# The last two output-projection weight tiles in plain float32, and the last 512 KB of w_out moved behind the last gate tile as two column halves

### Which function is being tuned?

```python
mod = jax.nn.silu(c) @ w_ada + b_ada                 # (1, 6144)
shift, scale, gate = jnp.split(mod, 3, axis=-1)
u = x * (1 + scale[:, None, :]) + shift[:, None, :]
h = u @ w_in
...                                                  # pooling and attention branches, merged
merged = g_pool * (y_pool @ w_pool_up) + g_attn * (y_attn @ w_attn_up)
out = merged @ w_out                                 # w_out is 2048 x 2048
return _layernorm(DEEPNORM_ALPHA * x + gate[:, None, :] * out, ln_g, ln_b)
```

### What was edited?

The stream's last places become: mod 45, ("out", 3, 2), mod 46, the first 512 KB of ("out", 3, 3), mod 47 in two parts, and then the last 512 KB of ("out", 3, 3) as two transfers of 256 KB, one for each half of 256 columns (its columns are reordered on the host). Both ("out", 3, 2) and ("out", 3, 3) are multiplied in plain float32. The fourth chunk of the projection is accumulated in two PSUM banks, 256 columns each, so all its products work on 256 columns instead of 512. ScalarE now copies the last gate rows from PSUM, and VectorE reads the projection from PSUM.

```diff
-WHOLE = ("out", 3, 3)
+WHOLE = (("out", 3, 2), ("out", 3, 3))
+FRONT = TILE // 2
...
-STREAM += [("mod", _n) for _n in range(2 * NK + len(GATE_AFTER), 3 * NK)]
+for _n in range(2):
+    STREAM.insert(len(STREAM) - 2 + _n, ("mod", 3 * NK - 3 + _n))
+STREAM.append(("mod", 3 * NK - 1))
...
+        def last_bank(h):
+            return ps[:, 3 + h, 0:HALF]
+        def half_cols(h):
+            return slice(FRONT + h * 2 * HALF, FRONT + (h + 1) * 2 * HALF)
...  SyncE
-                if tile == ("mod", 3 * NK - 1):
+                if tile == ("w", NW - 1):
+                    sp.dma_start(raw[:, n % RAW, 0:FRONT], w_stream[:, n, 0:FRONT]).then_inc(landed[n % RAW], 16)
+                elif tile == ("mod", 3 * NK - 1):
                     for i in range(LAST_PARTS):
                         sp.dma_start(raw[:, n % RAW, part_cols(i)], w_stream[:, n, part_cols(i)]
                                      ).then_inc(part_landed[i], 16)
+                    w = SLOT_OF["w", NW - 1]
+                    for h in range(2):
+                        sp.dma_start(raw[:, w % RAW, half_cols(h)], w_stream[:, w, half_cols(h)]
+                                     ).then_inc(half_landed[h], 16)
...  ScalarE
-            act.wait_ge(w_used, used("out", 3, 3))
-            nc.scalar.copy(last_out, ps[:, 3]).then_inc(out_copied, 1)
+            for h in range(2):
+                act.wait_ge(row_done, 4 + h)
+                nc.scalar.copy(gate_row[:, OUT_COLS[3 + h]], ps[:, 7 - h, 0:HALF]).then_inc(row_copied, 1)
...  VectorE, gated(n), for the two halves
-                    dve.wait_ge(out_copied, 1)
-                    dve.wait_ge(row_done, n + 1)
-                    product, row = last_out[:, (n - 3) * HALF:(n - 2) * HALF], ps[:, 10 - n, 0:HALF]
+                    dve.wait_ge(half_done, n - 2)
+                    product = last_bank(n - 3)
...  VectorE, after the last weight tile's turn
+            mod_column(3 * NK - 3)
             gated(2)
             residual(2)
             statistics(2)
-            for n in range(2 * NK + len(GATE_AFTER), 3 * NK - 1):
-                mod_column(n)
+            mod_column(3 * NK - 2)
             last_mod_column()
...  TensorE, the plain float32 tiles
-                    pe.wait_ge(m_raw_made, 1)
-                    for kk in range(KT):
-                        ins = nc.tensor.matmul(ps[:, bank], m_raw[:, kk * P:(kk + 1) * P],
-                                               raw[:, slot(("w", m)), blocks[kk]], start=False, stop=kk == KT - 1)
+                    pe.wait_ge(m_raw_made, quarter - 1)
+                    at = (quarter - 2) * NB
+                    for kk in range(KT // 2 if last else KT):
+                        for h in range(2):
+                            ins = nc.tensor.matmul(last_bank(h), m_raw[:, at + kk * P:at + (kk + 1) * P],
+                                                   raw[:, slot(("w", m)), half_of(kk, h)], start=False, stop=False)
                     ins.then_inc(w_used, 1)
                     continue
...  TensorE, ("out", 3, 0) and ("out", 3, 1)
+                if (stage, chunk) == ("out", 3):
+                    pe.wait_ge(m_lo, 4)
+                    for kk in range(KT):
+                        k = quarter * KT + kk
+                        for h in range(2):
+                            product_hi(last_bank(h), stationary[:, 0, k], stationary[:, 1, k], high[:, half_of(kk, h)],
+                                       first and kk == 0)
+                    pe.wait_ge(w_lo, m - N1 + 1)
+                    for kk in range(KT):
+                        for h in range(2):
+                            ins = product_lo(last_bank(h), stationary[:, 0, quarter * KT + kk],
+                                             low[:, half_of(kk, h)], False)
+                    ins.then_inc(w_used, 1)
+                    continue
...  TensorE, the end
+            def last_half(h):
+                pe.wait_ge(half_landed[h], 16)
+                for kk in range(2):
+                    at = half_cols(h).start + kk * HALF
+                    ins = nc.tensor.matmul(last_bank(h), m_raw[:, 3 * NB // 2 + kk * P:3 * NB // 2 + (kk + 1) * P],
+                                           raw[:, slot(("w", NW - 1)), at:at + HALF], start=False, stop=kk == 1)
+                ins.then_inc(half_done, 1)
+
             spread_last_gate(0)
+            last_half(0)
             spread_last_gate(1)
+            last_half(1)
```

More of the change, by code:

```diff
@@ L180, in hybrid_layer @@
         m_attn = arena[:, 7168:7680]
-        m_raw = arena[:, 8192:8704]
-        last_out = arena[:, 7680:8192]
+        m_raw = arena[:, 8192:9216]
         ps = ctx.enter_context(nc.psum_tensor("ps", [P, 8, NB], F32))
@@ L191, in hybrid_layer @@
         wg_landed = sem("wg_landed")
+        half_landed = [sem(f"half_landed{n}") for n in range(2)]
         part_landed = [sem(f"part_landed{n}") for n in range(LAST_PARTS)]
@@ L246, in hybrid_layer @@
         row_copied = sem("row_copied")
-        out_copied = sem("out_copied")
+        half_done = sem("half_done")
         zg_made = sem("zg_made")
@@ L320, in split_w @@
             def split_w(m):
-                if WEIGHTS[m] == WHOLE:
+                if WEIGHTS[m] in WHOLE:
                     return
@@ L413, in split_m @@
                 act.wait_ge(w_used, used("in", 12, QUARTERS - 1))
-                if n == 3:
-                    nc.scalar.mul(m_raw, ps[:, 4 + n % 2], 0.5).then_inc(m_raw_made, 1)
+                if n >= 2:
+                    nc.scalar.mul(m_raw[:, (n - 2) * NB:(n - 1) * NB], ps[:, 4 + n % 2], 0.5).then_inc(m_raw_made, 1)
                 nc.scalar.mul(m_t[:, 0, 4 * n:4 * n + 4].rearrange("p c t -> p (c t)"), ps[:, 4 + n % 2], 0.5
@@ L612, in gated @@
                 wait(dve, z_made, n)
+                dve.wait_ge(row_copied, n + 1)
                 if n < 3:
                     dve.wait_ge(w_used, used("out", n, 3))
-                    dve.wait_ge(row_copied, n + 1)
-                    product, row = ps[:, n], gate_row[:, cols]
-                else:
-                    dve.wait_ge(out_copied, 1)
-                    dve.wait_ge(row_done, n + 1)
-                    product, row = last_out[:, (n - 3) * HALF:(n - 2) * HALF], ps[:, 10 - n, 0:HALF]
-                nc.vector.tensor_tensor(m_attn[:, 0:width], product, row, ALU.mult).then_inc(zg_made, 1)
+                    product = ps[:, n]
+                else:
+                    dve.wait_ge(half_done, n - 2)
+                    product = last_bank(n - 3)
+                nc.vector.tensor_tensor(m_attn[:, 0:width], product, gate_row[:, cols], ALU.mult).then_inc(zg_made, 1)
             def residual(n):
@@ L707, in product_hi, with half_of @@
             def product_hi(bank, a_hi, a_lo, w_hi_part, first):
-                nc.tensor.matmul(ps[:, bank], a_hi, w_hi_part, start=first, stop=False)
-                nc.tensor.matmul(ps[:, bank], a_lo, w_hi_part, start=False, stop=False)
+                nc.tensor.matmul(bank, a_hi, w_hi_part, start=first, stop=False)
+                nc.tensor.matmul(bank, a_lo, w_hi_part, start=False, stop=False)
             def product_lo(bank, a_hi, w_lo_part, last):
-                return nc.tensor.matmul(ps[:, bank], a_hi, w_lo_part, start=False, stop=last)
+                return nc.tensor.matmul(bank, a_hi, w_lo_part, start=False, stop=last)
+            def half_of(kk, h):
+                return slice(kk * NB + h * HALF, kk * NB + (h + 1) * HALF)
             def turn(bank, at, src):
@@ L937, in _ @@
                 pe.wait_ge(w_hi, m - N1 + 1)
+                if (stage, chunk) == ("out", 3):
[12 more added lines that the diff above has]
+                    continue
                 for kk in range(KT):
                     k = quarter * KT + kk
-                    product_hi(bank, stationary[:, 0, k], stationary[:, 1, k], high[:, blocks[kk]], first and kk == 0)
+                    product_hi(ps[:, bank], stationary[:, 0, k], stationary[:, 1, k], high[:, blocks[kk]],
+                               first and kk == 0)
                 pe.wait_ge(w_lo, m - N1 + 1)
                 for kk in range(KT):
-                    ins = product_lo(bank, stationary[:, 0, quarter * KT + kk], low[:, blocks[kk]],
+                    ins = product_lo(ps[:, bank], stationary[:, 0, quarter * KT + kk], low[:, blocks[kk]],
                                      last and kk == KT - 1)
                 ins.then_inc(w_used, 1)
+            def last_half(h):
[5 more added lines that the diff above has]
+                ins.then_inc(half_done, 1)
             spread_last_gate(0)
+            last_half(0)
             spread_last_gate(1)
+            last_half(1)
 def shape_constants(core):
@@ L995 @@
     w_o = phase2(np.asarray(w_out)[0])
+    w_o[3, 3, :, FRONT:] = w_o[3, 3, :, FRONT:].reshape(P, 2, 2, HALF).transpose(0, 2, 1, 3).reshape(P, FRONT)
     by_stage = {"first": lambda c, q: w_in1[q], "in": lambda c, q: w_in2[c, q], "up": lambda c, q: w_up[c, q],
```

### Where does the old version spend its time?

One profiled execution on the slowest core, in us unless ns is written; L12 is line 12 of the kernel. 1 busy time (PEld: TensorE's weight loads), 2 busy tenths in 40 slices (PEclk: granted clock), 3 DMA queues, 4 the chain that ended last, 5 costly groups with the idle time before them and its releaser, 6 DMA issues.

```text
span 498.3 us, 4205 instructions; the slowest of 8 cores (494.7 to 498.3 us)
## 1 busy us (share of the span) xinstructions
PE 404.8 (81%) x1640; PEld 265.0 (53%) x1640; DVE 336.3 (67%) x322; ACT 189.9 (38%) x192; POOL 0.2 (0%) x4
## 2 busy tenths in 40 slices
PE   4887974786878579875989899987999889999950
PEld 4832321232323224654767678875788567776630
DVE  0446266444626641875988899788777889988986
ACT  2600000000000003553676664545776566675500
POOL 0000000000000000000000000000000000000000
PEclk9987989798889888998899999999899989999985
DMA  8999999999999999999999999999999999999952
GB/s 218 294 337 329 344 339 338 339 314 341 335 339 343 330 337 327 340 324 343 337 336 343 326 344 335 329 337 334 339 335 341 310 343 336 339 341 341 337 178 84
DMA packets 23347, 160.21 MB, mean 322 GB/s; under 512 B 2848, under 2 KB 2976, under 8 KB 4384
## 3 DMA queue, kind: packets, MB, share of 16 engines
q1 hardware_dynamic: 22464, 157.42, 93.8%
q10 hardware_dynamic: 864, 2.53, 2.0%
HBM read 158.89 MB, written 1.05 MB: 321 GB/s over the span
## 4 chain that ended last, share of the span: by engine, by line
DMA 49%; PE 27%; DVE 13%; ACT 6%; issue 3%; ACTq 1%; DVEq 0%; SPq 0%
DMA raw<-w_stream 49%; PE ps L760 6%; DVE lo L487 5%; PE ps L714 5%; PE ps L709 4%; PE ps L710 4%; ACT hi L327 4%; DVE raw L464 3%; PE ps L772 3%; PE ps L722 2%; DVE arena L537 1%; ACT arena L385 1%; PE ps L762 1%; PE ps L765 1%; PE ps L840 1%
## 5 line engine op out<-in xcount | busy, mean ns | idle before, releaser
L487 DVE TENSOR_TENSOR lo<-raw,hi 128x2048 fp32r<-128x2048 f32 x75 | 171.4, 2289 | 54.5 <-ACT hi L327 54.3
L327 ACT CAST hi<-raw 128x2048 fp32r<-128x2048 f32 x75 | 143.0, 1909 | 104.8 <-DMA raw<-w_stream 104.7
L464 DVE CUSTOM_DVE_ANT_0 raw<-raw,c,columns_sb 128x2048 f32<-128x2048 f32 x47 | 110.3, 2347 | 89.9 <-DMA raw<-w_stream 83.2
L760 PE MATMUL ps<-raw,x_in 128*128 128x512 f32 x128 | 78.5, 771 | 43.4 <-DMA raw<-w_stream 35.6
L709 PE MATMUL ps<-hi,u_own 128*128 128x512 f32 x236 | 97.1, 412 | 13.9 <-ACT hi L327 13.7
L710 PE MATMUL ps<-hi,u_own 128*128 128x512 f32 x236 | 94.0, 398 | 0.0
L760 PEld LDWEIGHTS ps<-raw,x_in 128*128 128x128 f32 x128 | 29.8, 244 | 85.7 <-DMA raw<-w_stream 51.1
L714 PE MATMUL ps<-lo,u_own 128*128 128x512 f32 x236 | 66.5, 403 | 5.8 <-DVE lo L487 5.2
L709 PEld LDWEIGHTS ps<-hi,u_own 128*128 128x128 f32 x236 | 45.4, 192 | 28.4 <-ACT hi L327 12.6
L714 PEld LDWEIGHTS ps<-lo,u_own 128*128 128x128 f32 x236 | 42.5, 189 | 24.1 <-DVE lo L487 16.3
L348 ACT CAST u_own<-x_in 128x128 fp32r<-128x128 f32 x16 | 4.8, 298 | 130.6 <-DVE x_in L504 130.6
(11 more groups left out here) (98 smaller groups left out, 238.6 us busy)
## 6 DMA issues: line engine op xcount, KB each, us to landing
raw<-w_stream SPq DMA_DIRECT2D x147, 1024.0 KB, 19.3
x_in<-xt ACTq DMA_DIRECT2D x4, 512.0 KB, 10.6
arena<-w_grp SPq DMA_DIRECT2D x1, 1024.0 KB, 19.2
raw<-w_stream SPq DMA_DIRECT2D x2, 512.0 KB, 18.3
out<-z SPq DMA_DIRECT2D x4, 256.0 KB, 3.2
early<-consts ACTq DMA_DIRECT2D x1, 416.0 KB, 22.5
ident<-identity SPq DMA_DIRECT2D x1, 64.0 KB, 5.4
columns_sb<-cols SPq DMA_DIRECT2D x1, 52.0 KB, 3.7
```

What stands on the lines that cost most here:

```text
L327: nc.scalar.copy(hi[:, m % HI], raw[:, slot(("w", m))]).then_inc(w_hi, 1)
L464: nc.vector.tensor_tensor_reduce(out=tile, in0=tile, in1=c2[:], scale=0.5, scalar=bias[:, n:n + 1], op0=ALU.mult, op1=ALU.add, accum_out=m ...
L487: nc.vector.tensor_tensor(lo[:, s], raw[:, s], hi[:, m % HI].bitcast(F32), ALU.subtract).then_inc(w_lo, 1)
L760: nc.tensor.matmul(ps[:, bank], u_full[:, k, T:], raw[:, s, n * NB:(n + 1) * NB], start=k == 0, stop=k == NK - 1)
```

### How fast was the old version?

| | |
|---|---|
| time, median of 3 runs | 501.21 us (500.43 to 501.63) |
| the profiled execution's own time | 500.1 us |
| its span (slowest core) | 498.3 us; the eight cores 494.7 to 498.3 us |
| mean DMA rate over the span | 322 GB/s, 160.21 MB |
| busy: PE / VectorE / ScalarE | 81% / 67% / 38% |
| chain that ended last | DMA 49%, PE 27%, DVE 13%, ACT 6% |

### What was predicted before the run?

The weight stream was taken to set the pace until its last byte, with a serial tail behind; the second turn's start, 1.5 to 2.1 us off 486.13, was summed to 1.8 us less, 499.4 us, 8 in 10 between 498.3 and 501.0.

### What happened to the run time?

Change in run time: -0.43%.

The changed kernel takes 498.87 us (median of 5 runs, 498.37 to 499.63) against 501.16 us (median of 5) for the kernel before, measured in turns on one chip. The ratio is 0.9957, with a 95% interval of 0.9944 to 0.9970: about 2.2 us less. The profiled execution has a span of 497.1 us on its slowest core; the others have 493.6 to 496.0 us. It is another core than before (core 1 instead of core 7), and its stream of weights ended at 483.75 us, 2 us later than core 7's did before, so the two slowest spans are only 1.2 us apart.

The account below looks back on a forecast made before the run.

Parts of the forecast that it names:

- The stream ends when it did: Stream of weights: the change moves no bytes out; before it, the transfers end at about 481.5 us.
- the last transfers might land a few tenths later: End of the weight stream: the last transfers have shorter rows, which may land a few tenths later.
- Mod 47 done at about 482 instead of 484.7 us: VectorE's last gate-tile reduction: with 512 KB, about 1.6 us of stream, behind it, it finishes at about 482, not 484.7.
- The second turn at 484 to 484.7 us, 1.5 to 2.1 us less: VectorE's work on the second 256 columns: starts at 484 to 484.7 us, 1.5 to 2.1 us off 486.13.
- The half was sized at 0.9 us: TensorE behind the last byte: a half of 256 columns with two float32 blocks costs 0.9 us.
- Weight loads might set the pace and make TensorE 3 us late, which gives back about half of the gain: Fourth-chunk products: 24 loads take 4.6 us per tile against 3.1 us of stream; TensorE enters the last halves at about 483.
- A half-speed clock as the way to a slower end: TensorE's last products at granted clock 0.50: 2.5 us of work takes 5, time about 501.9 us; slower by over 0.2%: 0.10.

### Why was the prediction right?

The prediction was 499.4 us, 1.8 us less, and the measured time 498.87 us, about 2.2 us less.

**The main cause.** Behind the last byte of the stream of weights stands a chain of work that ends the kernel. Before, that chain began with VectorE's backlog: the reduction of the last gate tile was done only 2.77 us behind the last byte, and the layer norm's aggregation began at 5.72 us. The change puts 512 KB of weights behind that gate tile, so its reduction (two parts of 1.28 us) is nearly covered by stream (done at 0.45 us), and TensorE's products on 256 columns follow instead, 1.13 us to the first half and 1.03 us for the second, which overlaps VectorE's first turn. Aggregation begins at 3.78 us, 1.94 us earlier (medians of the eight cores). With the last weight tile whole ahead of the last gate tile, so that nothing stood behind it, the tail was 5.55 us and the ratio 1.0017.

**The stream ends when it did.** Right: median 481.50 us before, 481.75 us after. No byte was saved, and no wait of the stream. That the last transfers might land a few tenths later is not settled by these 0.25 us, as the cores' ends lie up to 3.5 us apart.

**Mod 47 done at about 482 instead of 484.7 us.** Right: 482.0 us on core 7, which was the slowest before with 484.7 us. In the medians it moved from 2.77 to 0.45 us behind the last byte, 2.3 us. On the core that was slowest after, whose stream ended 2 us later, it was done at 484.2 us.

**The second turn at 484 to 484.7 us, 1.5 to 2.1 us less.** The size is right: 4.20 us behind the last byte became 2.29 us, 1.91 us less, and on core 7 the turn starts at 483.85 us. What it waits for is another thing than forecast. The prediction had VectorE take it up when the second product is done. In the trace that product is done about 0.15 us earlier, and VectorE comes to it straight from its first turn; its only wait is 0.5 us for the first half's product. So of the 2.3 us that VectorE gained 0.5 went into this wait, and the two turns start 1.34 instead of 1.50 us apart. The half was sized at 0.9 us and took 1.13 us.

**Weight loads might set the pace and make TensorE 3 us late, which gives back about half of the gain.** This did not come true. The 0.19 us of one load is its recorded duration and not its pace. Before, products on 512 columns with a load each started every 0.23 us (core 7):

```profile
466.54 0.39 PE L710 MATMUL ps<-hi,u_own 128*128 128x512 f32 x1
466.76 0.39 PE L709 MATMUL ps<-hi,u_own 128*128 128x512 f32 x1
```

The timeline of the changed kernel's slowest core, products on 256 columns, shows a start every 0.12 us:

```profile
468.35 0.28 PE L726 MATMUL ps<-hi,u_own 128*128 128x256 f32 x1
468.46 0.28 PE L727 MATMUL ps<-hi,u_own 128*128 128x256 f32 x1
468.58 0.28 PE L726 MATMUL ps<-hi,u_own 128*128 128x256 f32 x1
```

Then 24 products take 24 x 0.12 = 2.9 us and fit under the 3.1 us of stream that a tile takes, and TensorE had idle time ahead of the last tile's front half (0.53 us on that core, 0.88 us on core 7). On weight loads, the Trainium skill, page "TensorE: Matmul & The Clock Gate", section "LDWEIGHTS (loading the stationary operand)", has the time go by the columns loaded, 128 / 1.2 = 107 ns as an estimate from its rule. The trace does not speak against it: the pace of 0.12 us lies just above it. Whether load or product sets this pace is not shown. The forecast's 1.8 us is the middle of the 1.5 to 2.1 us above, with nothing taken off for this loss. The tail became 1.94 us shorter, and the interval of the ratio stands for 1.5 to 2.8 us less, so it holds both the forecast and the tail.

**A half-speed clock as the way to a slower end.** It did not happen in the changed kernel: all eight cores were granted 1.00 until the last product, and TensorE's idle times over the last two weight tiles were at most 1.74 us. But it is real, and it is why the gate tiles belong between the weight tiles. With the two gate tiles put back behind both weight tiles, TensorE was idle for 3 to 4 us, the granted clock fell to 0.50, the first half took 1.8 to 2.1 us on seven of the eight cores, the tail was 5.55 us and the ratio 0.9997, so the whole gain was gone. With three useless products in that gap the tail was 4.19 us and the ratio 0.9975. So of the 1.77 us that the order of the gate tiles is worth in the tail, 1.36 us are TensorE's clock and about 0.4 us VectorE's earlier start; the prediction had only the latter in its sum. The same page of the Trainium skill, section "Part 1: The HAM clock gate", has the clock halved for an idle TensorE and full for a busy one; the trace agrees, with 0.50 behind 3.75 us of idle time.

**What each part is worth**, as the tail without it less the tail with it: the 512 KB behind the last gate tile 1.8 us, the gate tiles ahead 1.8 us, the last 512 KB as two halves in two banks, instead of one transfer and one bank, 1.6 us, the plain float32 of the second last weight tile 0.7 us. They add up to far more than 1.94 us, for the tail is a chain of two engines: whichever part is missing, one of them is late again. All four also hold some cores whose granted clock fell to 0.50 near the end: on the cores at 1.00 the first is 1.5 us (median 5.28 us) and the third 1.6 us. The first also holds the gate rows' place behind the last products.

**What stays open.** The ratios of three variants lie 0.1 to 0.2% higher than their tails alone would give: that with nothing behind the last gate tile (5.55 us, 1.0017), that with the second last tile split (4.50 us, 0.9989), and that with one bank, which has 0.3 us less tail than the kernel before and a ratio of 1.0007, with an interval from 0.9996 to 1.0018. They ran on a chip where no trace of the kernel before exists, and its tail there is not known. Each tail is from one traced execution, and the time is that of the slowest core: cores at half clock (tails of up to 7.2 us) may account for a slower end, which is not shown. The pieces that the tail falls into are shown; their sum in microseconds of the whole kernel is known only for the full change.

### What carries over to other kernels?

Where a stream sets the pace, the last bytes should be those whose work behind their landing is shortest and can be cut in pieces that overlap the next engine; here 512 KB of weights in two halves of columns did better than a gate tile whose reduction was serial. When you reorder the end, look at TensorE's idle time too: a gap of 3 to 4 us ahead of its last, serial products took back 1.36 of the 1.53 us of tail that the kernel with the gate tiles behind the weights otherwise gained. Read the tail from the last byte on each core, not from the start of the span, when the cores' streams end microseconds apart.

### What did the runs show of the hardware?

- A float32 product that is thrown away can pay: 2.74 us of unused matmuls in a gap kept the granted clock at 1.00 on seven of eight cores and took the ratio from 0.9997 to 0.9975.
- The first of two transfers of 256 KB at the end of the stream is usable only shortly ahead of the last byte: on core 7 its products start at 481.25 us, and the last bytes move before 481.50 us. With one transfer of 512 KB the product started 0.35 us behind the last byte. In the medians the start moved by 0.7 us, and the first product is 1.98 - 1.13 = 0.85 us shorter, which together is the 1.6 us that the halves bring to the first turn.
- Products on 256 columns with a weight load each started every 0.12 us, although a load is recorded with 0.19 us; on 512 columns they started every 0.23 us.
- Float32 products of two blocks of 256 columns took 1.13 us at a granted clock of 1.00 and up to 2.08 us at 0.50.
